# Split weight slots of a two-layer decoder trunk, placed 8 bytes apart within 512

**Trace summary.** The page is one execution under the profiler, slowest core; times in us unless marked ns, Lnnn a source line. Parts: engine busy times, 40 slices in busy tenths (PEclk is TensorE's granted clock), DMA queues, the critical chain, the costliest instruction groups (busy, mean ns, idle before and its releaser), DMA issues.

```text
span 220.8 us, 3972 instructions
## 1 busy us (share of the span) xinstructions
PE 213.6 (97%) x1596; PEld 202.9 (92%) x1596; DVE 168.2 (76%) x230; ACT 140.0 (63%) x218; POOL 14.3 (6%) x38
## 2 busy tenths in 40 slices
PE   7999999999999999999999999999999999999990
PEld 3899999999999999999999999988999999998880
DVE  2897996989978999899777998869426879548433
ACT  5893997999895985715496907833028570185353
POOL 4587000000000000000000000000000000000000
PEclk9999999999999999999999999999999999999997
DMA  6999877740654299303499366480900640000005
GB/s 172 383 406 422 350 278 284 275 178 3 202 194 177 76 355 355 168 3 83 103 338 377 150 236 238 178 304 0 371 12 0 202 181 0 3 0 0 3 0 190
DMA packets 9505, 40.01 MB, mean 181 GB/s; under 512 B 1296, under 2 KB 2960, under 8 KB 5776
## 3 DMA queue, kind: packets, MB, share of 16 engines
q1 hardware_dynamic: 9200, 39.46, 48.7%
q10 hardware_dynamic: 288, 0.31, 0.4%
HBM read 37.66 MB, written 1.05 MB: 175 GB/s over the span
## 4 chain that ended last, share of the span: by engine, by line
PE 86%; DVE 8%; ACT 2%; issue 2%; POOL 0%; DVEq 0%; ACTq 0%; POOLq 0%
PE work L302 60%; PE acc L302 25%; DVE wlo L811 3%; DVE rot L979 1%; PE work L461 1%; ACT whi L552 1%; ACT xn L733 0%; ACT xn L725 0%; DVE xt L1069 0%; DVE tr L981 0%; DVE ti L981 0%; DVE hh L1005 0%; DVE work L990 0%; DVE ti L983 0%; DVE tr L983 0%
## 5 line engine op out<-in xcount | busy, mean ns | idle before, releaser
L302 PE MATMUL work<-hhi,whi 128*128 128x256 f32 x304 | 87.6, 288 | 0.0
L302 PE MATMUL work<-hlo,whi 128*128 128x256 f32 x304 | 84.9, 279 | 0.0
L302 PE MATMUL work<-hhi,wlo 128*128 128x256 f32 x304 | 84.9, 279 | 0.0
L811 DVE TENSOR_TENSOR wlo<-raw,whi 128x2048 fp32r<-128x2048 f32 (+2 forms) x35 | 70.9, 2043 | 6.5 <-ACT whi L552 5.8
L552 ACT ACTIVATE whi<-raw 128x2048 fp32r<-128x2048 f32 (+2 forms) x35 | 59.2, 1712 | 1.0 <-DMA raw<-w 0.8
L302 PEld LDWEIGHTS work<-hhi,wlo 128*128 128x128 f32 x304 | 57.6, 189 | 0.0
L302 PEld LDWEIGHTS work<-hhi,whi 128*128 128x128 f32 x304 | 57.2, 188 | 0.3
L302 PEld LDWEIGHTS work<-hlo,whi 128*128 128x128 f32 x304 | 57.2, 188 | 0.3
L715 ACT ACTIVATE ix<-work,rtok 128x256 f32<-128x256 f32 x8 | 3.4, 472 | 30.9 <-PE work L302 30.9
L302 PE MATMUL acc<-yhi,whi 128*128 128x256 f32 x64 | 18.0, 281 | 0.0
L302 PE MATMUL acc<-ylo,whi 128*128 128x256 f32 x64 | 18.0, 281 | 0.0
(11 more groups left out here) (116 smaller groups left out, 331.7 us busy)
## 6 DMA issues: line engine op xcount, KB each, us to landing
raw<-w SPq DMA_DIRECT2D x29, 1024.0 KB, 5.4
rr<-w_r SPq DMA_DIRECT2D x4, 512.0 KB, 5.5
raw<-first SPq DMA_DIRECT2D x7, 256.0 KB, 5.1
raw<-w SPq DMA_DIRECT2D x2, 512.0 KB, 6.5
xt<-sq SPq DMA_DIRECT2D x16, 64.0 KB, 2.0
xt<-first SPq DMA_DIRECT2D x3, 256.0 KB, 4.1
out_t<-xt SPq DMA_DIRECT2D x3, 256.0 KB, 2.3
sq<-g_last SPq DMA_DIRECT2D x1, 512.0 KB, 9.2
```

The source lines that it names most:

```text
L302: return pe.matmul(o, w_, x_, start=start, stop=stop, skip_group_check=True)
L811: tt(wlo[s][:, piece(n, c)], raw[n % NRAW][:, piece(n, c)], f(whi[s])[:, piece(n, c)], ALU.subtract)\
```

**Timings so far.**

- time, median of 3 runs: 222.98 us (222.4 to 224.34)
- the profiled execution: time, span: 222.63 us, 220.8 us
- busy in the span: PE, PE weight load, VectorE, ScalarE, GpSimd: 213.6, 202.9, 168.2, 140.0, 14.3 us
- matmuls: 1596
- granted TensorE clock, mean: 0.993
- from HBM, over the span: 175 GB/s

**Computes.**

```python
def recurrent_mixer(h, w_in, conv_w, conv_b, w_r, b_r, w_i, b_i, lam, w_out):
    proj = h @ w_in                                  # 1024 x 2048
    xb, gate = proj[..., :LRU_WIDTH], proj[..., LRU_WIDTH:]
    xb = causal_depthwise_conv(xb, conv_w, conv_b)
    y = rg_lru(xb, w_r, b_r, w_i, b_i, lam)
    return (y * jax.nn.silu(gate)) @ w_out           # 1024 x 1024

def attention_mixer(h, w_in, w_out, cos, sin):
    proj = h @ w_in                                  # 1024 x 4096
    q, k, v, gate = jnp.split(proj, 4, axis=-1)
    ...
    o = moba_attention(rotary(q), rotary(k), v)
    return (o * jax.nn.silu(gate)) @ w_out           # 1024 x 1024

x = x + recurrent_mixer(rms_norm(x, rg_norm), ...)
x = x + attention_mixer(rms_norm(x, at_norm), ...)
return rms_norm(x, final_norm)
```

**Modification.** The ten slots become slices of one buffer, `split`. Slot j starts 8 x j bytes further on within 512 than slot 0, and `whi[j]` and `wlo[j]` stay at the same place within 512. `gap_w` and `gap_h` become smaller. `hhi`, `hlo`, `yhi` and `ylo` stay at byte 256 within 512; the slots start at 48, 56, 64, 72 and 80, which makes the distances 304, 312, 320, 328 and 336. `xt` moves from byte 64 to byte 128 within 512. The order and the shapes of all instructions are as before.

```diff
--- before.py
+++ after.py
@@ -35,6 +35,7 @@
           "Q0 K0 V0 S0 Q1 K1 V1 S1 Q2 P0 K2 V2 S2 Q3 K3 V3 S3 P1 P2 P3").split()
 N = {name: n for n, name in enumerate(CHUNKS)}
 NRAW, NSPLIT = 4, 5
+LINE = 128
 
 PIECES = {1: 4, 2: 2}
 
@@ -82,11 +83,12 @@
 
         raw = [sb(f"raw{j}", CHUNK) for j in range(NRAW)]
 
-        sb("gap_w", 16)
-        whi = [sb(f"whi{j}", CHUNK, F32R) for j in range(NSPLIT)]
-        wlo = [sb(f"wlo{j}", CHUNK, F32R) for j in range(NSPLIT)]
+        sb("gap_w", 8)
+        split = sb("split", 2 * NSPLIT * CHUNK + LINE + 4 * NSPLIT, F32R)
+        whi, wlo = ([split[:, at:at + CHUNK] for at in (4 + (first_ + j) * CHUNK + 2 * j + line for j in range(NSPLIT))]
+                    for first_, line in ((0, 0), (NSPLIT, LINE)))
         xt = sb("xt", KT * T)
-        sb("gap_h", 48)
+        sb("gap_h", 32)
         hhi, hlo = sb("hhi", KT * T, F32R), sb("hlo", KT * T, F32R)
         sq = sb("sq", KT * T)
         cg = sb("cg", (NCONST + 3) * KT)
```

**Estimate beforehand.** The prediction took TensorE to bound the kernel, its last-ending chain being 86% PE. It summed 222.98 us before, 0 for the matmul intervals and 0.2 us for the splits to 223.2 us, range 220.3 to 228.5 us.

**Outcome.** Slower: a run takes 0.62% more time than it did.

| | before | after |
|---|---|---|
| time, median of 22 runs each | 222.87 us | 224.34 us |
| range of the runs | 222.06 to 224.34 us | 223.23 to 225.03 us |
| ratio, 95% interval | | 1.0062 (1.0047 to 1.0078) |
| span of the profiled execution | 220.8 us | 222.8 us |

What follows compares the result with a forecast made beforehand.

Steps and rivals of the forecast that it cites:

- nothing happens: Whole kernel: TensorE's intervals add 0 us and the splits 0.2 us; within 1% had chance 0.53.
- the placement can cost or give TensorE time and nothing else: Instructions, columns, waits and transfers stay; only TensorE, ScalarE and VectorE access speed can change the time; splits allowed 0.2 us.
- I expect the interval to stay 0.117 us in all five: Matmuls of 256 columns in the five weight slots: starts stay 0.117 us apart, or slots balance; 0 us in the sum.
- within 16 bytes, four elements, of the old distance little changes: Weight slots against h and y: all stay within 16 bytes of the present distance, the middle exactly; 0 us.
- The way to the slower side: Bad starts or distances cost 0.005 us in four fifths of 1,390 matmuls, 5.6 us, giving 228.6 us; over 1% slower 0.30.
- The bound of 15 us that placement could give back,: About 1,390 matmuls on split weights, 0.010 to 0.015 us each open to placement: some 15 us at most.

**Why the prediction was right in its outcome, and which of its steps missed.**

The prediction was 223.2 us with a range of 220.3 to 228.5 us and within 1% as the likeliest case; measured were 224.34 us, 0.62% (0.47 to 0.78%) more. The outcome was within 1%, but it was not the "nothing happens" that the sum was built on: TensorE's intervals grew by 2.3 us where the sum had 0 for them, and the time stayed near the forecast in part by luck, because about 1.0 us of that fell into waits that were there already.

**Main cause.** The 8 byte steps took TensorE's quick pace away in four of the five weight slots. In the kernel before, matmuls of 256 columns on split weights start every 113 or every 118 ns, and the places of the operands in SBUF decide whether the quick pace can occur. Before, 433 of 1,255 such intervals were of at most 114 ns, after the change 96, and the sum of all 1,255 grew from 145.9 to 148.0 us, by 2.1 us: 1.58 us where the four displaced slots had been quick, 0.40 us where these had been slow already (in one chunk of weights the mean rose from 117.9 to 119.8 ns), and 0.16 us in the slot that stayed. The 90 intervals of the 512 column matmuls on split weights grew from a mean of 230.7 to 233.0 ns, another 0.2 us. About 1.0 us of that was hidden in three places where TensorE had waited for the softmax in the kernel before (the lag of the kernel after behind that of before fell there from 1.48 to 1.28, from 1.94 to 1.28 and from 1.87 to 1.69 us). This leaves about 1.3 us, close to the 1.4 us measured.

That the steps are the cause is shown by taking them out alone: with all slots back at byte 64 and the rest of the change kept, the ratio to the kernel before was 0.9999 (0.9978 to 1.0020), and the quick stretches (six intervals that average under 114.6 ns) were back: 420 of 1,145, against 404 before and 62 after.

The profiled execution lost 2.0 us, as its first matmul on split weights also started 0.94 us later (13.10 against 12.16 us); with the slots back at byte 64 it started later still, at 13.21 us, and the time of ten runs was that of before. By these times, this start is no part of the change's price, within 0.2%. The one trace of that kernel would not say so by itself: there a lag of 0.85 us or more lasted until 177 us, and two chunks that were quick there and slow in the kernel before made up 0.4 us of it.

**What the quick pace needs.** Two things together fit all the runs:
- the distance of 320 within 512 from h and y to the weights. With all slots at byte 80 and h and y at 256 (distance 336) there was no quick stretch, the mean interval was 118.75 ns and the ratio 1.0088; with h and y moved on to 272 (distance 320) three quarters of the stretches were quick, the mean was 114.5 ns and the ratio 0.9943. Only h and y moved between the two. Slots at 128 with h and y at 256, both multiples of 64 but 384 apart, had no quick stretch (118.7 ns, ratio 1.0112).
- starts that are not off by 8 bytes on both sides. Slots at 72 with h and y at 264, again 320 apart, had no quick stretch and the slowest pace of all, 120.3 ns, ratio 1.0187.

In the changed kernel the slots at 48 and 80 have the wrong distance; those at 56 and 72 have the wrong distance and a start that is no multiple of 16 bytes. Which of the two would be enough to slow those two is not settled: slots at 56 with h at 256 (118.1 ns, ratio 1.0055) have both as well. Two more questions are open: whether distances that no run here tried would do as well as 320, and whether 512 bytes is the length after which places repeat.

**Step: the placement can cost or give TensorE time and nothing else.** Right. Both splits took what they took before (2043 and 1712 ns a piece before, 2043 and 1711 after). The 0.2 us allowed for them was not needed.

**Step: "I expect the interval to stay 0.117 us in all five" slots, "or one slot to lose what another wins".** This step missed. The 0.117 us had been read from one stretch, at 30 us, and taken for the whole kernel. A third of the intervals were at 113 ns, in other chunks, and those had something to lose. The balance of slots did not come either: all four displaced slots lost, on both sides of the old distance. The one slot that kept it holds six chunks of weights in turn and was mainly quick in two of them both before and after, but not in the same two: V1 and V2 lost the pace (113.4 to 117.8 ns), O0 gained it (117.8 to 113.4 ns) and K0 in part (117.7 to 115.4 ns).

**Step: within 16 bytes, four elements, of the old distance little changes.** This missed too. 16 bytes of h, with the weights at byte 80, moved the ratio from 1.0088 to 0.9943.

**The way to the slower side** was named rightly, starts and distances that cost TensorE per matmul, with 0.005 us in four fifths of the matmuls, 5.6 us. The price per interval was near (118 less 113 ns), the number was not: most of the loss came from the intervals that had been quick, a third of the 1,255. As a size it was too large: the intervals lost 2.3 us and the kernel 1.4 us. It was no bound for other places either, as slots at 72 with h and y at 264 brought the mean interval to 120.3 ns and cost 4.2 us.

**The bound of 15 us that placement could give back,** from 0.107 us for 256 columns at 2.4 GHz, was not reached by any run: the best steady pace seen is 113 ns. In the Trainium skill, "TensorE: Matmul & The Clock Gate", section "Wait — 56ns, not 53.3ns?", back-to-back matmuls start every N / 2.4 GHz plus about 2.5 ns once warm, which makes an estimate of 109.2 ns for 256 columns. The traces differ, 113 or 118 ns at a granted clock of 1.00, and the measurement decides for this float32r stream.

**Other engines' traffic as the cause.** The two paces do not follow it. Windows of the kernel before over a quick chunk of weights (G0), a slow one (G3) and a quick one (K1):

```profile
core 0: us, PE busy (x) PEld busy (x) DVE busy (x) ACT busy (x) POOL busy (x), PEclk, DMA share, GB/s
19.80:24.20 4.40, 4.40 (x41) 4.40 (x40) 3.95 (x9) 3.64 (x5) 1.09 (x5) 1.00 1.01 420
60.80:66.30 5.50, 5.50 (x50) 5.50 (x49) 3.95 (x4) 5.45 (x6) 0.00 (x0) 1.00 0.55 197
121.50:127.00 5.50, 5.50 (x51) 5.50 (x50) 5.05 (x6) 5.50 (x4) 0.00 (x0) 1.00 0.35 146
```

VectorE and ScalarE are at least as busy in K1 as in the slow chunk, the DMA engines are far busier in G0 (a share of 1.01 against 0.55) and less busy in K1 (0.35), and the clock is 1.00 in all three. The Trainium skill, "SBUF — State Buffer", section "SBUF: two separate sides", has it that TensorE's reads wait on no other engine and on no DMA; these rows agree with that. What is left is TensorE's own two reads, the weight load and the moving operand. That they hinder each other at some distances is the likely reading; the runs show the dependence on the places, and the mechanism stays open.

**What to carry to other kernels.**

Before you call TensorE's interval a constant, read it in several stretches: a kernel whose matmuls all overlap can hold two paces, and the one that you did not look at is what a change of addresses can take away. Where TensorE sets the time and loads a new operand for every matmul, the places of the loaded and of the moving buffer within 512 bytes are a tuning knob worth a per cent or two here (0.9943 to 1.0187 at six settings), and both have to be set: their distance, and where each starts. Check every slot that takes turns, since one that is off loses the pace with no pause that would show in the waits. That all slots share a place is not enough: with all at byte 56 the kernel was as slow as with the 8 byte steps (1.0055 against 1.0062).

**What the hardware showed that I had not expected.**

- The pace of a chunk is carried from chunk to chunk and changes mostly where other matmuls come between, or where the place or the kind of the next chunk's operands changes. With the slots at byte 64 and h and y at 256 both paces occur with the same places: in the kernel before K1 ran at 113.3 ns and G3 at 117.8 ns, and in the kernel with the slots put back at byte 64 K1 ran at 117.8 ns and V3 at 113.4 ns. What picks one is open, and so is how often each chunk is quick over many executions, as each kernel has one trace.
- With the slots at byte 80 and h and y at 272 every chunk of 256 columns with the weights as the loaded operand ran at 113.3 to 114.7 ns, while the four V chunks, with h as the loaded and the weights as the moving operand, all ran at 118.4 ns. In the kernel before, two of the four V chunks ran at 113.4 ns. So places that are best for one role of the two operands need not be best for the other. Which is loaded does not decide it alone: the matmuls of 512 columns load y and move the weights, and at these same places they had the shortest mean interval of all runs, 227.1 ns (230.7 ns in the kernel before).
- Ratio and mean interval do not follow one another exactly: 118.7 ns with the slots at 128 and h and y at 256 came with 1.0112, and 118.75 ns with the slots at 80 with 1.0088; the two intervals of the ratios (1.0089 to 1.0135 and 1.0072 to 1.0104) overlap. What is gained or lost is partly hidden in the waits for the softmax and, with 80 and 272, in a wait of 0.7 us for a split.
